# One fused decoder block on 8 cores: a new beginning with 16 small products on a 64-column tile, and forgetting attention's q and output gate as plain row blocks

## The diff under test

- The load queue starts the first weight block ahead of the parameter rows, and blocks 1 and 2 ahead of the small columns. The turns of x no longer wait for the parameters until their last eighth.
- The small columns' high and low parts stand side by side on 64 columns of the array: 16 products instead of 24, and the turn back adds the two halves (`fold`). They come after the second convolution instead of the first.
- `fq` and `fo` are no longer split. Their weights are read as whole rows (128 x 1024), into buffers that are free in this phase, and multiplied in plain float32 with the core's 64 rows (`h_own`, the sum of high and low). Two column halves go to the two halves of the array's columns. An item is two of the eight row blocks, four products; the result is copied once and turned once for `fq` and once for `fo`.
- Order: each `gq` unit is followed by two plain items, and ten of the twelve items stand between the convolutions, two after the last. The decay rows and products of chunk 0 come earlier, and the waits ahead of the first chunk are moved to where they are needed.

```diff
@@ -79,17 +79,33 @@
 
     conv_items = [(n, GK + n * P) for n in range(H)] + [(H + n, GV + n * P) for n in range(H)]
 
-    own_items = [(kind, n, col) for kind, col in (("gq", GQ), ("fq", FQ), ("fo", FO)) for n in range(D // WIDE)]
+    plains, PLAIN = [], ("fq", "fo")
+
+    def plain_item(kind, n, col):
+
+        at = w_in[0].rearrange("(k p) n -> p k n", p=P)
+        plains.extend(at[:, k, col:col + D] for k in range(n * STEP, (n + 1) * STEP))
+        return Item(kind, n, len(plains) - STEP, STEP)
+
+    STEP = 2
+    NSTEP = KT // STEP
+    own_items = [part for n in range(D // WIDE) for part in
+                 (("gq", n, GQ), *[(kind, n % 2 * 2 + s, col) for kind, col in (("fq", FQ), ("fo", FO))[n // 2:n // 2 + 1]
+                                   for s in range(2)])]
     phase1, left = [], list(own_items)
-    TAIL, ALONE_CONVS = 4, 5
+    TAIL, ALONE_CONVS = 2, 5
+
+    def own_item(kind, n, col):
+
+        return plain_item(kind, n, col) if kind in PLAIN else wide_item(kind, n, (w_in, col))
+
     for m, (n, col) in enumerate(conv_items):
         phase1.append(item("conv", n, narrow(w_in, col)))
         due = (len(own_items) - TAIL) * (m + 1 - ALONE_CONVS) // (len(conv_items) - ALONE_CONVS)
         while len(own_items) - len(left) < due:
-            kind, k, at = left.pop(0)
-            phase1.append(wide_item(kind, k, (w_in, at)))
-    for kind, k, at in left:
-        phase1.append(wide_item(kind, k, (w_in, at)))
+            phase1.append(own_item(*left.pop(0)))
+    for some in left:
+        phase1.append(own_item(*some))
     fills = [wide_item("fv", n, (w_in, FV)) for n in range(D // WIDE)]
     NV = len(fills)
...
-            wsm_lo = sb("wsm_lo", [P, KT, P], F32R)
-            pad_own = sb("pad_own", [P, 15 * P])
-
-            h_own = sb("h_own", [P, KT, P], F32R)
+            wsm = sb("wsm", [P, KT, LINE])
+            wsm2 = sb("wsm2", [P, KT, 2 * LINE], F32R)
+            fold = sb("fold", [P, LINE])
+            pad_own = sb("pad_own", [P, 32 * P + P - LINE])
+
+            h_own = sb("h_own", [P, KT, OWN])
         with ExitStack() as part:
             def sb(name, shape, dt=F32):
...
@@ -509,6 +527,16 @@
 
             return t.rearrange("p a n -> p (a n)")
 
+        def plain_slot(b):
+
+            return (spare[:, 0, :], flat(probs[:, :, :]), flat(pT[:, :, :]), flat(Yn[:, :, :]), flat(Vb[:, :, :]),
+                    nat[:, 1, :])[b % len(plain_loaded)]
+
+        def plain_copy(kind):
+
+            at = PLAIN.index(kind) * T
+            return nat[:, 0, at:at + T]
+
         KT_POS, VN_POS = (5, 7, 24, 26), (6, 8, 25, 30)
...
@@ -656,16 +684,17 @@
         QUADS = [slice(q, q + 2 * BS) for q in range(0, P, 2 * BS)]
 
 
-        CONV, TURNED = ("conv",), ("gq", "fq", "fo")
         unit_of, own_of, turn_of, conv_of, bank_of = {}, {}, {}, {}, {}
         for i, it in enumerate(phase1):
             if it.kind == "conv":
                 bank_of[i] = len(unit_of) % 4
                 unit_of[i] = len(unit_of)
+            elif it.kind in PLAIN:
+                bank_of[i] = 7
             else:
-                bank_of[i] = 6 + len(own_of) % 2
+                bank_of[i] = 6
                 own_of[i] = len(own_of)
-            if it.kind in TURNED:
+            if it.kind == "gq" or it.kind in PLAIN and it.n == NSTEP - 1:
                 turn_of[i] = len(turn_of)
 
         conv_seq = {}
...
                 for s in range(2):
                     conv_seq[("q", i - 1, s)] = len(conv_seq)
         NTURN = len(turn_of)
-        CONV_TURNS = [i for i in turn_of if phase1[i].kind == "gq"]
-        SMALL_AT, BACK_AT, GATE_AT, SUMS_AT = 0, 1, 2, 5
+        GQ_AT = [i for i in turn_of if phase1[i].kind == "gq"]
+        FQ_AT = [i for i in turn_of if phase1[i].kind == "fq"][0]
+        SMALL_AT, BACK_AT, GATE_AT, SUMS_AT = 1, 2, 3, 5
         GATED_AT = min(turn_of) - 1
 
         LAST_CONV = max(unit_of)
-        ROWS_AT, DECAY_AT = LAST_CONV - 1, LAST_CONV + 3
+        ROWS_AT, DECAY_AT = LAST_CONV - 4, LAST_CONV + 1
 
         def turn_bank(tau, s=0):
 
-            return 4 + (s if tau < len(CONV_TURNS) else tau % 2)
+            return 4 + s
 
         @block.sync
         def _(sp_):
             x_tiles = x.rearrange("(t p) d -> p t d", p=P)
             for t in range(TT):
                 sp_.dma_start(x_nat[:, t, :], x_tiles[:, t, :]).then_inc(x_loaded[t], 16)
+            def load(b):
+
+                if raw_before[b] >= 0:
+                    low_done(sp_, raw_before[b])
+                dst = raw_of(b).rearrange("p (k n) -> p k n", n=blocks[b].shape[2])
+                sp_.dma_start(dst, blocks[b]).then_inc(w_loaded[raw_slot[b]], 16)
+
+            load(0)
             for row, src in ((0, conv_w[0].rearrange("w (n p) -> (w n) p", p=P)),
                              (NMIX, norm_mix_w[0].rearrange("(n p) -> n p", p=P)),
                              (NFFN, norm_ffn_w[0].rearrange("(n p) -> n p", p=P)), (GNW, gdn_norm_w)):
                 sp_.dma_start(prm_rows[row:row + src.shape[0], :], src).then_inc(prm_loaded, 16)
 
-            def load(b):
-
-                if raw_before[b] >= 0:
-                    low_done(sp_, raw_before[b])
-                dst = raw_of(b).rearrange("p (k n) -> p k n", n=blocks[b].shape[2])
-                sp_.dma_start(dst, blocks[b]).then_inc(w_loaded[raw_slot[b]], 16)
-
             def load_post(i):
 
                 slot_free(sp_, i)
...
@@ -711,17 +742,31 @@
                     dst = post_slot(i)
                     sp_.dma_start(dst[:, lo:hi], src).then_inc(post_load(i), 16)
 
-            load(0)
-            w_cols = w_in[0].rearrange("(k p) n -> p k n", p=P)
-            sp_.dma_start(wsm[:, :, 0:2 * H], w_cols[:, :, GA:GA + 2 * H]).then_inc(small_loaded, 16)
-            sp_.dma_start(wsm[:, :, 2 * H:32], w_cols[:, :, FF:FF + FH]).then_inc(small_loaded, 16)
             for b in range(1, BASE_RAW):
                 load(b)
+            w_cols = w_in[0].rearrange("(k p) n -> p k n", p=P)
+            sp_.dma_start(wsm[:, :, 0:2 * H], w_cols[:, :, GA:GA + 2 * H]).then_inc(wsm_loaded, 16)
+            sp_.dma_start(wsm[:, :, 2 * H:32], w_cols[:, :, FF:FF + FH]).then_inc(wsm_loaded, 16)
             sp_.dma_start(bias_dt[:, :], dt_bias[0].partition_broadcast(P)).then_inc(small_loaded, 16)
             sp_.dma_start(bias_ff[:, :], fox_f_bias[0].partition_broadcast(P)).then_inc(small_loaded, 16)
             sp_.dma_start(alog[:, :], a_log[0].partition_broadcast(P)).then_inc(small_loaded, 16)
             sp_.dma_start(cum[:, :], pad[0].partition_broadcast(FH)).then_inc(pad_loaded, 16)
-            for b in range(BASE_RAW, ALONE + 11):
+            def load_plain(b):
+
+                past(sp_, plain_done, b + 1 - len(plain_loaded))
+                sp_.dma_start(plain_slot(b), plains[b]).then_inc(plain_loaded[b % len(plain_loaded)], 16)
+
+            begun_loads = BASE_RAW
+            for it in phase1:
+                if it.kind not in PLAIN:
+                    upto = ahead_of(it.last) + 1
+                    for b in range(begun_loads, upto):
+                        load(b)
+                    begun_loads = upto
+                else:
+                    for b in range(it.first, it.last + 1):
+                        load_plain(b)
+            for b in range(begun_loads, ALONE + 11):
                 load(b)
             for i in range(3):
                 load_post(i)
...
             select(tri, [[BS, NB], [0, BS]], BS - 1, -1, ALU.is_ge, 0.0).then_inc(consts_ready, 1)
-            row_power(2)
-            row_power(3)
+            for t in range(1, TT):
+                row_power(t)
             lows(0)
             select(ident_b[:, :], [[-1, P]], 0, 1, ALU.not_equal, 1.0).then_inc(consts_ready, 1)
 
...
@@ -925,21 +969,23 @@
             for i, it in enumerate(phase1):
                 if it.kind == "conv":
                     highs(ahead_of(it.last))
-                else:
+                elif it.kind == "gq":
                     highs(ahead_of(it.first))
-                act.wait_ge(block_done, it.last + 1)
                 bank = bank_of[i]
                 if it.kind == "conv":
+                    act.wait_ge(block_done, it.last + 1)
                     conv_begin(conv_seq["w", i], H + it.n, ps[:, bank, :], kv[:, :, it.n, :], T)
-                else:
-
+                elif it.kind == "gq":
+
+                    act.wait_ge(block_done, it.last + 1)
                     m = own_of[i]
-                    past(act, own_taken, m - 1)
-                    if it.kind == "gq":
-                        act.activation(stg[:, m % 2, :], ps[:, bank, 0:WIDE], ACT.Copy).then_inc(half_copied, 1)
-                    else:
-                        act.activation(stg[UP, m % 2, :], ps[LO, bank, 0:WIDE], ACT.Copy).then_inc(half_copied, 1)
+                    if m > 1:
+                        act.wait_ge(own_turned, turn_of[GQ_AT[m - 2]] + 1)
```

(177 more changed lines are left out.)

9 lines of the change are left out of this document (1 added, 8 removed).

## The computation

```python
def hybrid_mixer(h, w_in, ...):
    proj = h @ w_in                      # h is 512 x 1024, w_in is 1024 x D_IN, float32
    (gq, gk, gv, gz, ga, gb, fq, fk, fv, ff, fo, mga, mgb) = jnp.split(proj, offs, axis=-1)
    qkv = jax.nn.silu(causal_depthwise_conv(jnp.concatenate([gq, gk, gv], axis=-1), conv_w))
    cq, ck, cv = jnp.split(qkv, 3, axis=-1)      # cq and ck are L2-normalized per head
    g = -jnp.exp(a_log) * jax.nn.softplus(ga + dt_bias)      # 8 columns
    beta = jax.nn.sigmoid(gb)                                # 8 columns
    o_a = gated_delta_rule_chunked(cq, ck, cv, g, beta)
    ...                                  # norm, gain, times silu(gz)
    log_f = jax.nn.log_sigmoid(ff + fox_f_bias)              # 16 columns
    o_b = forgetting_attention(fq, fk, fv, log_f)
    o_b = o_b * jax.nn.sigmoid(fo)
    y = sigmoid(mga) * (o_a @ w_branch_a) + sigmoid(mgb) * (o_b @ w_branch_b)
    return y @ w_out

h = x + hybrid_mixer(rms_norm(x, norm_mix_w), ...)
h = h + swiglu(rms_norm(h, norm_ffn_w), w_gate, w_up, w_down)
out = rms_norm(h, norm_final_w)
```

## The kernel as it stood

| | before |
|---|---|
| median of 3 runs (lowest, highest) | 504.55 us (503.2, 526.1) |
| profiled execution: its time, span of the slowest core | 505.72 us, 504.0 us |
| granted TensorE clock, median of cores 0 to 3 / 4 to 7 | 0.979 / 0.958 |
| busy in the span: TensorE, its weight loads, VectorE, ScalarE, GpSimd | 94%, 67%, 50%, 36%, 26% |
| TensorE busy in 0 to 12.5, 12.5 to 25, 25 to 37.5 us | 0.10, 10.76, 9.42 us |
| TensorE busy in 137.5 to 150, 150 to 162.5 us | 9.93, 10.57 us |
| granted clock in those two stretches | 0.94, 0.77 |
| load of a 512 KB block into `raw`, median from issue to landing | 5.3 us |
| bytes moved, mean rate; rate in most of 300 to 490 us | 92.75 MB, 184 GB/s; 313 to 352 GB/s |

### One profiled run, no edit

One profiled execution on the slowest core, in us unless ns is written; L12 is line 12 of the kernel. 1 busy time (PEld: TensorE's weight loads), 2 busy tenths in 40 slices (PEclk: granted clock), 3 DMA queues, 4 the chain that ended last, 5 costly groups with the idle time before them and its releaser, 6 DMA issues.

```text
span 504.0 us, 7908 instructions; the slowest of 8 cores (492.8 to 504.0 us)
## 1 busy us (share of the span) xinstructions
PE 471.2 (94%) x3089; PEld 337.9 (67%) x3089; DVE 252.5 (50%) x685; ACT 181.4 (36%) x306; POOL 130.9 (26%) x102
## 2 busy tenths in 40 slices
PE   0879999999978999999999999999999989999995
PEld 0768868888866999999877887777357423443331
DVE  1773546758789881258624686348951511000311
ACT  4635646655764423432333322432224300001200
POOL 5521113444675352115541041111300100000000
PEclk9989999999987999999999999999999888888887
DMA  8693325566755133261520801999999999999950
GB/s 214 136 260 118 108 61 148 144 166 173 209 142 150 38 85 85 44 168 42 107 62 3 235 16 27 293 317 340 332 320 323 272 352 323 344 329 313 342 199 21
DMA packets 62630, 92.75 MB, mean 184 GB/s; under 512 B 5505, under 2 KB 46578, under 8 KB 62594
## 3 DMA queue, kind: packets, MB, share of 16 engines
q1 hardware_dynamic: 62594, 92.26, 62.3%
HBM read 91.99 MB, written 0.26 MB: 183 GB/s over the span
## 4 chain that ended last, share of the span: by engine, by line
PE 67%; DVE 13%; issue 12%; SPq 3%; DMA 3%; POOL 1%; ACT 1%; DVEq 0%; POOLq 0%; ACTq 0%
PE ps L1534 21%; PE ps L1576 12%; PE ps L1552 12%; PE ps L1896 6%; PE ps L1713 5%; PE ps L1505 3%; PE ps L1673 2%; PE ps L1621 1%; DMA alog<-in_a_log 1%; DVE ps L1351 1%; PE ps L1683 1%; PE ps L1522 1%; DMA raw<-in_w_in 1%; DVE prod L1361 1%; SPq L717 1%
## 5 line engine op out<-in xcount | busy, mean ns | idle before, releaser
L775 POOL TENSOR_TENSOR w_lo<-raw,w_hi 128x1024 fp32r<-128x1024 f32 x22 | 54.7, 2485 | 71.8 <-ACT w_hi L884 71.8
L1534 PE MATMUL ps<-hl,w_hi 128*128 128x512 f32 x224 | 69.3, 391 | 1.0 <-DVE hl L1135 1.0
L1552 PE MATMUL ps<-w_hi,hl 128*128 128x256 f32 x280 | 52.6, 287 | 0.0
L1159 DVE SCALAR_TENSOR_TENSOR cv<-ps,prm,cv 128x511 f32<-128x511 f32 (+5 forms) x72 | 43.9, 614 | 16.1 <-ACT cv L915 14.0
L1534 PE MATMUL ps<-hl,ext_hi 128*128 128x512 f32 x160 | 49.7, 392 | 0.0
L1534 PEld LDWEIGHTS ps<-hl,w_hi 128*128 128x128 f32 x224 | 41.6, 188 | 10.4 <-issue 1.2
L1552 PEld LDWEIGHTS ps<-w_hi,hl 128*128 128x128 f32 x280 | 43.8, 191 | 0.6 <-issue 0.5
L1534 PE MATMUL ps<-hl,w_lo 128*128 128x512 f32 x112 | 43.7, 390 | 0.0
L1552 PE MATMUL ps<-w_lo,hl 128*128 128x256 f32 x140 | 39.9, 285 | 0.0
L884 ACT ACTIVATE w_hi<-raw 128x1024 fp32r<-128x1024 f32 x25 | 26.5, 1059 | 24.1 <-PE ps L1552 13.2
L1534 PEld LDWEIGHTS ps<-hl,ext_hi 128*128 128x128 f32 x160 | 29.5, 188 | 5.9
(11 more groups left out here) (352 smaller groups left out, 956.7 us busy)
## 6 DMA issues: line engine op xcount, KB each, us to landing
raw<-in_w_in SPq DMA_DIRECT2D x40, 512.0 KB, 5.3
raw_ext<-in_w_in SPq DMA_DIRECT2D x12, 512.0 KB, 6.1
raw_late<-in_w_in SPq DMA_DIRECT2D x8, 512.0 KB, 10.9
raw_head<-in_w_in SPq DMA_DIRECT2D x7, 512.0 KB, 5.2
kv<-in_w_branch_a SPq DMA_DIRECT2D x5, 512.0 KB, 15.1
raw_late<-in_w_gate SPq DMA_DIRECT2D x5, 512.0 KB, 13.5
raw_late<-in_w_up SPq DMA_DIRECT2D x5, 512.0 KB, 19.1
kv<-in_w_down SPq DMA_DIRECT2D x5, 512.0 KB, 17.3
```

The source lines that it names most:

```text
L775: pool.tensor_tensor(split_of(n, 1), raw_of(n), split_of(n, 0), ALU.subtract)\
L1159: last = dve.scalar_tensor_tensor(out=cv[:, u % 2, tap:n], in0=src[:, 0:n - tap], scalar=prm[:, col:col + 1], in1=cv[:, u % 2, tap:n], op0 ...
L1534: last = pe.matmul(ps[:, bank, :], slot(b, wl, k * P, P), hl[:, k, xl, :], start=(k, n) == (0, 0), stop=(k, n) == (KT - 1, 2))
L1552: last = pe.matmul(dst(at), hl[:, k, xl, t * P:(t + 1) * P], slot(first + s, wl, n * WIDE, WIDE), start=(s, n, m) == (0, 0, 0) and at % 2 ...
```

## On the chip

Faster: a run takes 2.8% less time than it did.

The changed kernel takes 487.97 us (median of 4 runs, 487.36 to 492.31), the kernel before 504.06 us in the runs beside them (median of 4): ratio 0.9717, 95% interval 0.9653 to 0.9782, that is 16.1 us less. The profiled execution took 487.36 us, with a span of 485.5 us in its slowest core.

What follows compares the result with a forecast made beforehand. The prediction took TensorE to set the pace in the first 170 us. Gains of 6.4 + 0 + 12.6 = 19 us, less 1 or 2 us for the later weight stream, gave 487 us, range 480 to 499.

Steps and rivals of the forecast that it cites:

- The beginning: Start of the kernel: second convolution fills TensorE's 3.9 us wait, 16 small products replace 24 (2.5 us); 6.4 us gained.
- Between the convolutions: Four split fq or fo units, about 8.6 us, become six plain items, 7.4, plus turns about 1; worth nothing within 1 us.
- Behind the last convolution: From last convolution to long fill run, 27.6 us: four split units become two items, 15 us stay, 12.6 gained.
- The transfer of 5.75 us: Between last convolution and long fill run: a wait for a block's transfer, 5.75 of the 27.6 us.
- Everything behind is carried along: After the long fill run starts: all moves along earlier, less 1 or 2 us where the later weight stream starts less early.
- The way to end slower: 16 row-block loads in the one load queue delay convolution blocks; TensorE waits about 5.3 us at several items; 516 us, slower 0.06.
- the prediction's three terms: Gains at the start, between the convolutions and after the last one: 6.4 + 0 + 12.6 = 19 us.

Runs made afterwards that it cites:

- the new beginning alone: Kernel before, with only the new load order, turns of x and 16 small products after the second convolution; fq and fo split, old unit order: ratio 0.9876.

## Review

### Why the prediction was right, and where two of its steps missed

The prediction said 487 us, in 480 to 499, and the kernel took 487.97 against 504.06 before. The main cause of the gain is that TensorE's waits for VectorE are gone in two places, each with a stretch at the lower clock: 3.8 us for the split of the small weights at the start, and 4.1 us behind the last convolution, where VectorE was full with the splits of the `fq` and `fo` weights and the additions behind them. With the new beginning alone the kernel ran at 0.9876 of the time before; with the new beginning and only a quarter of the splits of the last ten `fq` and `fo` blocks it ran at 0.9705, within the noise the ratio of the whole change (0.9717).

- **The beginning**, foretold as 3.9 us of wait and 2.5 us for 16 products instead of 24: right in mechanism, a little small. In core 5, 7.7 us were gained by the end of the decay sums. The wait of 3.8 us went, and the small products fell from 7.41 to 3.70 us, since at 0.231 us each (3.70 / 16) the 24 would have taken 5.5 us at the full clock. So 1.9 us are the clock, which the prediction had priced at nothing: it took the 0.31 us per product of the slowed 24 for the 16 as well. With the small products put back behind the first convolution and the loads in their old order, 16 products as now, the wait was 3.7 us, the clock 0.76 between 25 and 30 us, and this stage ended 5.7 us later.
- **Between the convolutions**, foretold as worth nothing within 1 us: missed, 3.3 us were lost. The mis-sized term is the price of a plain product on the 64-column tile, taken as 0.31 us from a page row of 52 records in 16.1 us. Each such product has two records, and in this stage a record costs 0.234 us, so an item of four products took 1.87 us instead of 1.24: exactly what a split `fq` unit took. The plain blocks save TensorE nothing here. The units were miscounted too: four split units were set against the six items, but only three stood there (5.8 us against 11.2), and one `gq` unit moved behind the last convolution, which took 2.9 us out of this stage. Neither is in the sum, and they partly cancel.
- **Behind the last convolution**, foretold as 12.6 us less: 10.1 were measured (27.8 to 17.8 us in core 5), which is close by luck in part. Five split units stood there and not four, and a `gq` unit of 2.9 us that the sum does not have stands on the chain now. The reason given, that no split stands ahead of the items any more, is half of it. With the units still split and only two of them moved ahead of the last convolution, the stretch fell to 16.2 us; with the plain blocks in the old order it fell to 22.6. The two are two ways out of the same jam, ten blocks to be split in a row. Taken to the start of the long fill run, where the delay of the middle is counted too, they are worth 7.8 and 6.5 us alone and 9.1 together. The transfer of 5.75 us that the prediction read as a wait to be removed was not a wait of TensorE, whose waits there were all for VectorE, and it began only as one of VectorE's splits ended and freed its buffer (in core 5 at 152.11 and 152.13 us). With a quarter of the bytes of the ten blocks transferred nothing moved, but this transfer, of a later block, kept its size; what its own length costs is not shown. What is left after the change is a wait of 1.9 us for ScalarE, with a granted clock of 0.80 and 0.86.
- **Everything behind is carried along**, with 1 to 2 us taken off for the weight stream: nothing was lost. Core 5 takes 324.4 us from the long fill run to the end before and 324.5 after; the medians of cores 0 to 5 are 327.5 and 328.0.
- **The way to end slower**, that the row-block loads hold back the blocks behind them in the one load queue: the queue did wait, but TensorE hardly did. In core 6 of the changed kernel, first the queue's wait for the plain items, 0 to 170 us (us in total, times, longest), and below it the only wait of TensorE at a convolution, 0 to 200 us, which is for a split; it waited for no transfer:

```profile
SPq L757 <- PE ps L1565: 23.2, 6, 15.4
```

```profile
PE ps L1577 <- POOL w_lo L819: 0.9, 1, 0.9
```

So the sum of the prediction's three terms, 19 us, was too high for core 5 by 4.5 us: 1.3 too little in the beginning, 3.3 too much in the middle, 2.5 too much behind. The 2 us taken off for the end and the other cores, where the long fill run started 15.5 us earlier in the median, brought the number close to 16.1. The nearness of 487 to 487.97 owes something to errors that cancel.

### What to carry to other kernels

When a matmul stage alternates long units that want one weight block with short ones that want two, ask what the short ones cost the engines that prepare the weights, not only TensorE. A row of them without a long unit between is where the preparation becomes the bound. Removing the preparation and spreading the units both cure it, but only once: 6.5 and 7.8 us alone, 9.1 together. An idle time of TensorE costs its own length and then a stretch at a lower clock; here a wait of 3.7 us, filled with work that was ready, gave back 5.7. A transfer on the chain is not yet a wait of the engine that sets the pace: read that engine's own waits beside it. And before an effect is summed by stage, list from the loop itself which units stand in each stage. Before a row of the profile is used as a price, count how many records one product has.

### What the runs showed of the hardware

VectorE and GpSimd did not make their splits side by side: whichever began second took as long as the other still needed, and then its own time. This is read from the times of both; nothing else was varied. Alone, the low-part split of 128 x 1024 float32 took VectorE 1.22 or 1.23 us and GpSimd about 2.4. Timeline of core 5 with the new beginning alone, VectorE between 81 and 95 us and behind the last convolution:

```profile
81.32 1.22 DVE L1111 TENSOR_TENSOR w_lo<-raw_head,w_hi 128x1024 fp32r<-128x1024 f32 x1 [0.52 <-ACT stg L937]
...
93.28 1.22 DVE L1111 TENSOR_TENSOR ext_lo<-raw,ext_hi 128x1024 fp32r<-128x1024 f32 x1
...
139.42 3.14 DVE L1111 TENSOR_TENSOR w_lo<-raw_ext,w_hi 128x1024 fp32r<-128x1024 f32 x1
...
143.05 2.82 DVE L1111 TENSOR_TENSOR ext_lo<-raw,ext_hi 128x1024 fp32r<-128x1024 f32 x1
```

GpSimd in the same kernel:

```profile
93.46 3.29 POOL L774 TENSOR_TENSOR w_lo<-raw,w_hi 128x1024 fp32r<-128x1024 f32 x1 [0.52 <-ACT w_hi L882]
...
139.10 2.38 POOL L774 TENSOR_TENSOR w_lo<-raw,w_hi 128x1024 fp32r<-128x1024 f32 x1 [1.10 <-ACT w_hi L882]
141.53 3.25 POOL L774 TENSOR_TENSOR ext_lo<-raw,ext_hi 128x1024 fp32r<-128x1024 f32 x1
```

At 139.42 us GpSimd's split had 2.06 us left, and VectorE's took 3.14; at 143.05 it had 1.73 left, and VectorE's took 2.82. In this core, between 20 and 160 us, eight of VectorE's splits began within one of GpSimd's, with 0.55 to 2.06 us left, and each took what was left and 1.08 or 1.09 us. Where VectorE began first, as at 93.28 us, its split took 1.22 us and GpSimd's was the long one: 1.04 us left, 3.29 in all. So the jam feeds itself: when blocks come in a row, the two engines that share the splitting take turns, and a pair of blocks costs about 3.4 us (an estimate: 1.1 and 2.3 us, from these rows) while TensorE needs 1.87 us for the unit that wants them. Part of VectorE's busy time in the windows is this waiting. The Trainium skill, page "GPSIMD Engine Reference", section "Key points", says that GpSimd shares its memory interfaces with VectorE, with contention for VectorE's instructions that have two inputs in the on-chip memory; this trace agrees, with 1.22 against 3.14 us for such an instruction. No run here took GpSimd's splits away to show what the sharing costs the kernel.
